# Encoder block on eight cores: row tiles 5 to 8 asked for later, a third buffer for attention sums from the start, and one slot order for all steps

### Which function is being tuned?

```python
h = rmsnorm(x, g)
z = h @ W_in                       # [pool-in | pool-gate | q | k | v | attn-gate | gate logits]
y_a = (multiscale_pool(a_in) * silu(a_gate)) @ W_a      # windows 2/4/8/16, mean minus token, linear map
att = dilated_attention(q, k, v)   # 3 groups of 8 heads: (window, dilation) = (128,1), (512,4), (2048,16)
y_b = (att * silu(b_gp)) @ W_b     # groups combined by their softmax denominators
x = x + (sigmoid(gA) * y_a + sigmoid(gB) * y_b) @ W_out
y = rmsnorm(x, final_gain)
```

### What was edited?

Row tiles 5 to 8 are asked for when weight piece 4 has landed, not piece 3; there are four buffers `xrow` instead of two, the tiles are cast after the evictions of the queries, and the squares go ahead of the evictions of turned tiles. The projection `u` waits for each folded piece `wfe` alone. `LEAD = 0`, so the later steps' order holds from step 0 on. There are four `odb` buffers, of which slots below 28 use three; the third lies where the masks of the second group are, so these are loaded and flipped in step 7 instead of step 1 and 2. The bank of a scale batch (`rb`) is freed after its first copy, and the other copies read SBUF.

```diff
@@ -119,13 +119,18 @@
 
 
 
-LEAD = 8
+LEAD = 0
 
 
 def buffer_of(u):
 
 
-    return (u - 32) % 3 if 32 <= u < 70 else u % 2
+
+    if u < 28:
+        return u % 3
+    if u < 32:
+        return (u + 1) % 2
+    return (0, 1, 3)[(u - 31) % 3] if u < 70 else u % 2
 
 
 def stores_before(u, k):
@@ -157,8 +162,10 @@
         out.append(("bd", now, p))
     if (now, p) in BATCH_AT:
         out.append(("rb", BATCH_AT[now, p]))
-    if now in (2, 12):
-        out.append(("fl", 1 if now == 2 else 2, p))
+    if now == 7 and p >= 2:
+        out += [("fl", 1, 2 * p - 4), ("fl", 1, 2 * p - 3)]
+    if now == 12:
+        out.append(("fl", 2, p))
     if (now, p) in COLUMNS_AT:
         out.append(("rc", COLUMNS_AT[now, p]))
     return out
@@ -315,6 +322,9 @@
                 self.mark(("e",) + key, ("td", "ta")[key[2]], free=key)
             elif key[0] == "wf":
                 self.mark(("wfe", key[1]), ("wfD", "wfA")[key[1] % 2], free=key)
+            elif key[0] == "rb" and key[1] in STEP_OF:
+                self.mark(("rbn", key[1]), "rbn", free=key)
+                self.mark(("rbe", key[1]), "rbe")
             elif key[0] in ("rb", "rc", "fl"):
                 self.mark((key[0] + "e",) + key[1:], key[0] + "e", free=key)
             else:
@@ -433,7 +443,7 @@
     crow = at("crow", STT + 12288, [40, 128], F32)
     identf = at("identf", IDB, [128, 128], F32)
 
-    xrow = [at(f"xrow{i}", KB + 12288 + 2048 * i, [128, D], BF16) for i in range(2)]
+    xrow = [at(f"xrow{i}", o, [128, D], BF16) for i, o in enumerate((KB + 12288, KB + 14336, QB + 4096, QB + 6144))]
     identb = at("identb", KB + 16384, [128, 128], BF16)
     sqx = at("sqx", PMB, [128, D], BF16)
     onesf = at("onesf", IDB + 512, [128, 128], F32)
@@ -445,7 +455,7 @@
     qb = [at(f"qb{i}", QB + 4096 * i, [128, 4, T], BF16) for i in range(2)]
     psb = [at(f"psb{i}", PSB + 2048 * i, [128, 2, T], BF16) for i in range(2)]
     pmb = [at(f"pmb{i}", PMB + 2048 * i, [128, 2, T], BF16) for i in range(2)]
-    odb = [at(f"odb{i}", o, [128, 2, T], F32) for i, o in enumerate((ODB, ODB + 4096, UR))]
+    odb = [at(f"odb{i}", o, [128, 2, T], F32) for i, o in enumerate((ODB, ODB + 4096, MASK + 4096, UR))]
     rb = [at(f"rb{i}", RB + 3072 * i, [128, 640], F32) for i in range(3)]
     ur = at("ur", UR, [128, 9, T], BF16)
     band = at("band", BAND, [128, 8, 144], BF16)
@@ -702,7 +712,7 @@
 
         def rows_in(g):
 
-            for k in range(3):
+            for k in range(4):
                 sp.wait_ge(("spd", k), 32 * stores_before((64, 64, 96)[g], k))
             r = (1, 4, 16)[g]
             for k in range(2):
@@ -777,10 +787,13 @@
                         rs_in(S + 2)
                 if (S, p + 1) in COLUMNS_AT:
                     columns_in(COLUMNS_AT[S, p + 1])
-                if S in (1, 11) and p == 2:
-                    if S == 11:
-                        sp.wait_ge("sq", len(SQUARES))
-                    mask_in(1 if S == 1 else 2)
+                if S == 7 and p == 0:
+                    for name in ("spl", "spd"):
+                        sp.wait_ge((name, 2), 32 * stores_before(28, 2))
+                    mask_in(1)
+                if S == 11 and p == 2:
+                    sp.wait_ge("sq", len(SQUARES))
+                    mask_in(2)
                 if S == 23 and p == 0:
                     sp.wait_ge(*K.at[("e",) + last_use[23]])
                 if S == 23 and p == 0:
@@ -912,11 +925,10 @@
                 t = key[2]
                 if kind == "v":
                     weight_ready(S, 0)
-                else:
-                    for kc in (6, 7):
-                        pe.wait_ge(*K.at["wfe", kc])
                 out = fill(key)
                 for dc in range(8):
+                    if kind == "u":
+                        pe.wait_ge(*K.at["wfe", dc])
                     ins = PE.matmul(out, lhsT=xtokens(S, t, dc),
                                     rhs=w[:, 2, dc, :] if kind == "v" else wai[:, dc, :], start=(dc == 0), stop=(dc == 7))
             elif kind == "k":
@@ -947,7 +959,7 @@
             pe.wait_ge("xrow", t + 1)
             out = fill(key)
             for dc in range(4 * i, 4 * i + 4):
-                ins = PE.matmul(out[:, 128 * (dc % 4):128 * (dc % 4) + 128], lhsT=xrow[t % 2][:, 128 * dc:128 * dc + 128],
+                ins = PE.matmul(out[:, 128 * (dc % 4):128 * (dc % 4) + 128], lhsT=xrow[t % 4][:, 128 * dc:128 * dc + 128],
                                 rhs=identb[:, :], start=True, stop=True)
             filled(ins, key)
 
@@ -1211,12 +1223,12 @@
                 else:
                     if u > 4 * LEAD:
                         straight(u - 1, 0)
-                    straight(u - 1, 1)
+                        straight(u - 1, 1)
                     scores(u, 0)
                     scores(u, 1)
                     if u > 4 * LEAD:
                         crossed(u - 1, 0)
-                    crossed(u - 1, 1)
+                        crossed(u - 1, 1)
                     for key in first_groups(S + 1, p) + second_groups(S + 1, p):
                         project(key)
         for half in range(2):
@@ -1410,13 +1422,16 @@
             ACT.dma_start(out=pd_d.ap()[8 * g:8 * g + 8, :], in_=pvx[8 * g:8 * g + 8, g, :]).then_inc(sem("pdw"), 16)
         for t in range(5):
             evac(("v", 0, t))
-        act.wait_ge(("stg0", 3), 16)
+        act.wait_ge(("stg0", 4), 16)
         rows(9)
         convert(5)
         for t in range(5, 9):
             square()
-            evac(("tr", t, 1))
+            if t > 6:
+                evac(("tr", t - 2, 1))
         root(2)
+        evac(("tr", 7, 1))
+        evac(("tr", 8, 1))
         rows(13)
         for kc in range(8):
             evac(("wf", kc))
@@ -1484,9 +1499,9 @@
 
             tile, name, value = row_of(t)
             dve.wait_ge(name, value)
-            if t >= 2:
-                dve.wait_ge(*K.at["tr", t - 2, 1])
-            DVE.tensor_copy(out=xrow[t % 2][:, :], in_=tile[:, :]).then_inc(sem("xrow"), 1)
+            if t >= 4:
+                dve.wait_ge(*K.at["tr", t - 4, 1])
+            DVE.tensor_copy(out=xrow[t % 4][:, :], in_=tile[:, :]).then_inc(sem("xrow"), 1)
 
         def diagonals(b):
 
@@ -1508,6 +1523,8 @@
             if b in STEP_OF:
                 S, lo = (0, 512 * b) if b < 2 else (STEP_OF[b], 128)
                 DVE.tensor_copy(out=rb[S % 3][:, lo:lo + n], in_=src[:, 0:n]).then_inc(sem("rbn"), 1)
+                dve.wait_ge(*K.at["rbn", b])
+                src = rb[S % 3][:, lo:lo + n]
                 if 1 <= b < 8:
                     if S >= 2:
                         dve.wait_ge(*K.at[("e",) + last_use[S - 2]])
@@ -1678,7 +1695,7 @@
             n = 4 * c + dc // 2
             if n == 0:
                 for name in ("spl", "spd"):
-                    dve.wait_ge((name, 2), 32 * stores_before(70, 2))
+                    dve.wait_ge((name, 3), 32 * stores_before(70, 3))
             dve.wait_ge(("xt", n % 2), 16 * (n // 2 + 1))
             dve.wait_ge(("r2", c % 2), 16 * (c // 2 + 1))
             if c >= 3:
@@ -1746,13 +1763,11 @@
                 convert(3)
             if key == ("k", 0, 2, 0):
                 convert(4)
-            if key in (("q", 0, 2), ("q", 0, 3)):
-                row_cast(key[2] + 3)
             if key == ("wf", 0):
                 diagonals(2)
             evac(key)
-            if key in (("tr", 5, 0), ("tr", 6, 0)):
-                row_cast(key[1] + 2)
+            if key[0] == "q":
+                row_cast(key[2] + 5)
         DVE.tensor_scalar_mul(out=psh[:, :], in0=ps_f[:, :], scalar1=0.5).then_inc(sem("psh"), 1)
         DVE.tensor_scalar_mul(out=hbias[:, :], in0=bg_f[:, :], scalar1=0.5).then_inc(sem("hbias"), 1)
         for S in range(NSTEP):
```

### What does the profiler show before the change?

One profiled execution on the slowest core, in us unless ns is written; L12 is line 12 of the kernel. 1 busy time (PEld: TensorE's weight loads), 2 busy tenths in 40 slices (PEclk: granted clock), 3 DMA queues, 4 the chain that ended last, 5 costly groups with the idle time before them and its releaser, 6 DMA issues.

```text
span 1384.0 us, 26276 instructions; the slowest of 8 cores (1372.2 to 1384.0 us)
## 1 busy us (share of the span) xinstructions
PE 1340.1 (97%) x8912; PEld 668.7 (48%) x8912; DVE 818.5 (59%) x1195; ACT 605.0 (44%) x844; POOL 370.1 (27%) x329
## 2 busy tenths in 40 slices
PE   6699999998999999999999999999999999999997
PEld 3344444444555555555555544444444444444443
DVE  4535555453555565555656578857575757584635
ACT  4355555553453343333333342244444444444445
POOL 1000222221123433211111106633333333333320
PEclk9899999999999999999999999999999999999999
DMA  9667766665587767778787679656564656554442
GB/s 260 149 140 167 194 166 165 157 172 128 107 175 161 160 130 151 134 127 149 128 160 128 107 172 220 163 178 175 155 187 154 184 159 182 161 144 133 143 144 92
DMA packets 160626, 216.69 MB, mean 157 GB/s; under 512 B 48830, under 2 KB 94407, under 8 KB 160368
## 3 DMA queue, kind: packets, MB, share of 16 engines
q1 hardware_dynamic: 116592, 141.18, 36.1%
q0 software_dynamic: 31536, 39.72, 20.8%
q10 hardware_dynamic: 12368, 34.11, 8.4%
HBM read 203.21 MB, written 50.94 MB: 184 GB/s over the span
## 4 chain that ended last, share of the span: by engine, by line
PE 87%; DMA 5%; SPq 2%; DVE 2%; issue 2%; ACT 1%; POOL 0%; ACTq 0%; DVEq 0%; POOLq 0%
PE p_pj L920 13%; PE p_pj L928 10%; PE p_st L1104 8%; PE p_od L1063 5%; PE p_pj L939 5%; PE p_pj L936 4%; PE p_pj L1104 4%; PE p_st L920 4%; PE p_st L1115 4%; PE p_st L1126 4%; PE p_od L1104 3%; PE p_st L1015 3%; PE p_st L1048 3%; PE p_st L939 2%; PE p_pj L1015 2%; DMA s_stgf<-w_in 2%
## 5 line engine op out<-in xcount | busy, mean ns | idle before, releaser
L1353 ACT ACTIVATE s_psb<-p_st 128x1024 bf16<-128x1024 f32 x192 | 182.5, 985 | 257.4 <-PE p_st L1048 143.1
L928 PE MATMUL p_pj<-s_xnb,s_ws 128*128 128x320 bf16 (+2 forms) x992 | 165.4, 315 | 0.3
L920 PE MATMUL p_pj<-s_ws,s_xnb 128*128 128x512 bf16 x688 | 162.9, 383 | 0.0
L1904 POOL TENSOR_TENSOR s_merged<-s_mg 128x512 bf16<-128x512 f32 x64 | 84.9, 1327 | 268.2 <-DVE s_mg L1698 246.9
L1640 DVE TENSOR_TENSOR s_pmb<-s_psb,s_masks 128x1024 bf16<-128x1024 bf16 x128 | 88.9, 694 | 93.6 <-ACT s_psb L1353 93.1
L1914 POOL TENSOR_TENSOR s_o<-s_o,s_o 128x512 f32<-128x512 f32 x60 | 106.1, 1768 | 81.1 <-DMA s_o<-o_scr 76.5
L1649 DVE COPY s_odb<-p_od 128x1024 f32<-128x1024 f32 x96 | 117.1, 1220 | 15.5 <-PE p_od L1063 10.0
L928 PEld LDWEIGHTS p_pj<-s_xnb,s_ws 128*128 128x128 bf16 x992 | 93.9, 97 | 66.8 <-issue 3.6
L1873 POOL TENSOR_SCALAR s_ws<-s_stg,s_cst 128x512 bf16<-128x512 f32 x48 | 77.7, 1629 | 177.8 <-DMA s_stg<-w_in 177.8
L1063 PE MATMUL p_od<-s_pmb,s_va 64*128 64x192 bf16 (+2 forms) x1920 | 107.6, 227 | 9.9 <-DVE s_pmb L1640 6.7
L1541 DVE TENSOR_TENSOR s_kb<-p_pj,s_rb 128x320 bf16<-128x320 f32 (+2 forms) x124 | 65.4, 528 | 56.1 <-PE p_pj L928 56.1
(11 more groups left out here) (263 smaller groups left out, 2191.5 us busy)
## 6 DMA issues: line engine op xcount, KB each, us to landing
o_scr<-s_odb SPq DMA_DIRECT2D x192, 128.0 KB, 3.9
s_o<-o_scr SPq DMA_DIRECT2D x90, 256.0 KB, 5.9
s_rowb<-x ACTq DMA_DIRECT2D x38, 512.0 KB, 10.2
s_xt<-x_nat SPq DMA_DIRECT2D x32, 512.0 KB, 5.5
s_xnb<-x_res POOLq DMA_DIRECT2D x48, 320.0 KB, 6.5
s_xres<-x SPq DMA_DIRECT2D x28, 512.0 KB, 5.1
out<-s_xres SPq DMA_DIRECT2D x28, 512.0 KB, 3.0
s_stg<-w_in ACTq DMA_DIRECT2D x12, 1024.0 KB, 12.1
```

Source lines behind the costliest of these rows:

```text
L920: ins = PE.matmul(out, lhsT=xtokens(S, t, dc), rhs=w[:, 2, dc, :] if kind == "v" else wai[:, dc, :], start=(dc == 0), stop=(dc == 7))
L928: ins = PE.matmul(out[:, 0:n], lhsT=w[:, 0, dc, 128 * p:128 * p + 128], rhs=x[:, dc, c0:c0 + n], start=(dc == 0), stop=(dc == 7))
L1353: ACT.activation(out=psb[n % 2][:, :, 0:m], in_=st_of(u, half)[:, :, 0:m], func=AF.Exp, scale=0.125).then_inc(sem("exp"), 1)
L1904: POOL.tensor_tensor(out=merged[c % 2][:, oc, :], in0=mg[m % 2][:, 0, :], in1=mg[m % 2][:, 1, :], op=ALU.add).then_inc(sem("mrg"), 1)
```

### How long did it take before?

| | |
|---|---|
| median of 3 runs | 1384.93 us (1384.42 to 1384.96) |
| the profiled execution | 1385.01 us, span of its slowest core 1384.0 us |
| spans of the cores | 1372.2 to 1384.0 us |
| busy share | PE 97%, VectorE 59%, ScalarE 44%, GpSimd 27% |
| chain that ended last | PE 87%, DMA 5%, VectorE 2%, SyncE's queue 2%, issue 2%, ScalarE 1% |

### What happened to the run time?

Run time went down by 0.70%.

The changed kernel takes 1374.98 us (median of 5 runs, 1374.57 to 1378.48) against 1384.42 us for the kernel before (5 runs, 1382.03 to 1384.96): a ratio of 0.9930, 95% interval 0.9918 to 0.9942. Measured a second time beside other runs of the kernel before, it took 1372.05 us against 1382.59 us, a ratio of 0.9916 (0.9899 to 0.9934). It is 9 to 11 us faster. In some executions of several of these kernels two or more cores ran a stretch at a lower granted clock (0.81 in one trace) and the time was 10 to 250 us longer; ratios and intervals leave out nearly all of these. The spans of its cores are 1362.1 to 1374.3 us, those of before 1372.2 to 1384.0 us.

A forecast was written before the change was run, and what follows sets the result against it. TensorE was taken to set the time through steps 0 to 7, busy nearly throughout from 80 to 250 us. Sum: 1384.9 - 10 (order) - 5 (opening) + 2 (banks) = about 1372 us; predicted 1371.5, range 1364 to 1379.

The forecast's parts named there:

- The order saves time in each slot: Steps 0 to 7: running both halves together cuts short matmuls from 1.54 to 1.21 us in 31 slots, about 10 us.
- Two banks instead of four: Projections: scale batch fills wait for the queries' eviction, half a microsecond, eight times; with other short waits 2 us added.
- The opening: Before the first queries: last weight piece lands 4 to 5 us sooner, mixed-input projection begins sooner; 5 us saved.
- The stalls near 252 and 325 us: Two stalls at these times in the kernel hang on transfers and should stay.
- The third buffer and the mask load: Three buffers for the sums leave evictions unhindered; the later mask load has over two slots to land; no size given.
- The strongest other side: Each of 32 slots waits 0.5 us or more, later row tiles cancel weights' gain: about 1390 us; chance of slower 0.05.

### Why was the prediction right, and which of its terms were off?

The forecast was faster, 1371.5 us in a range of 1364 to 1379 us. Both measurements, 1374.98 and 1372.05 us, lie in it, 9 to 11 us under the kernel before where 13 were summed.

**The main cause.** Two parts make the gain, and they add. The new opening alone, put into the kernel before, makes it 4.5 us faster (1378.1 against 1382.6 us). The new slot order makes the first 32 slots 7.9 us shorter on the median core: with the order alone put back they took 293.3 us instead of 285.4, and the kernel 1381.7 us; 1.6 us of that is what the rest of the change costs when the order is old (291.7 us before), so against the kernel before the slots gained 6.3 us. Within the slots that is a gross gain of 11.7 us in 22 slots, less about 6 us in ten others that wait for a PSUM bank or took over the flips (the turning of the masks on TensorE).

**The order saves time in each slot: right, undersized.** The forecast took 1.54 - 1.21 = 0.33 us for each of 31 slots from the durations of the short matmuls. A plain slot went from 8.91 to 8.48 us, 0.43 us, and back to 8.91 when the old order was put back alone. The durations of the short matmuls held to the hundredth. The other 0.1 us is at the border to the projections: eight projection matmuls right behind the 64-row matmuls take 1.83 us, others 1.73 us, and a slot has one such group instead of two. The Trainium skill's page "TensorEngine Tiling (Array Packing)", section "Key Properties", says that changing the tiling mode drains TensorE; that fits the 0.1 us, though no run here separates a drain from other costs at that boundary.

**Two banks instead of four: the mechanism was right, its size was the step that failed.** The forecast named the wait of a scale batch (the matmuls that spread the row scales) for the eviction of the queries just ended, half a microsecond, eight times, and then entered 2 us. Its own product is 4 us. The trace has ten such waits of 0.69 us, 6.9 us: seven for scale batches, as these steps have seven and not eight, two for the flips that the change moved into step 7, one for the columns. With these moved ahead of the queries the waits for the eviction of the queries were gone, the scale slots fell from 10.32 to 9.57 us, the floor of the 32 slots (the fastest core of each slot, added up) from 283.3 to 279.0 us, and the kernel took 1365.9 us. The Trainium skill's page "Perfetto Trace Analysis", section "Optimization Strategy", says that a gap that keeps its size and returns through a stretch can mean that SBUF or PSUM is short of buffers; by that rule, the trace agrees, ten times 0.69 us for one bank.

**The sum came nearer than its terms, which is luck in part.** Taken slot by slot, 31 times 0.43 us is 13.3 us where the forecast had 10; the floor of the slots fell by 5.4 to 5.9 us only, so that the rest of the change cost some 7.5 to 8 us where it had 2 (an estimate from these numbers), 6.9 of them the ten waits. An order 3 us too small and a price 5 to 6 us too small lie on opposite sides of the sum.

**The opening: right.** Forecast 5 us; the first slot begins 5.4 us sooner on the median core, 4.0 on the slowest, and the part alone is worth 4.5 us. The reason given held too: the last weight piece lands sooner (converted at 41.13 us, not 46.88, on the slowest core, and on the median core 7.0 us sooner in one trace and 3.8 in the other, where 4 to 5 were forecast) once four row tiles of 512 KB no longer travel beside it, and with the opening put back alone it was converted at 47.11 us and TensorE stood 7.34 us again. Part of the gain is the clock: in the kernel before, after the idle stretch of 7.76 us, the queries ran at a granted clock of 0.53,

```profile
49.00:55.00 6.00, 5.32 (x14) 1.94 (x15) 0.69 (x1) 1.47 (x3) 0.00 (x0) 0.53 0.95 179
```

near the lower of the two levels (1.2 GHz), and in the changed kernel, with 0.36 us of idle ahead, at the full one:

```profile
43.00:51.00 8.00, 7.64 (x40) 3.51 (x38) 2.96 (x5) 1.84 (x4) 0.06 (x1) 1.00 1.06 241
51.00:60.00 9.00, 3.07 (x28) 1.78 (x25) 4.63 (x8) 4.63 (x10) 0.00 (x0) 0.76 0.63 133
```

(Columns: stretch, its length, busy us of PE, PEld, VectorE, ScalarE and GpSimd with counts, clock, DMA share, GB/s; the first is the kernel before.) The first 16 matmuls took 3.61 us instead of 6.04. The idle time moved into the stretch from 51 to 60 us, where TensorE waits for the late row tiles (a wait of 3.8 us and one of 1.2 us), and the clock falls there.

**The stalls near 252 and 325 us, said to hang on transfers, should stay: right in the main, under another name.** In the kernel before they cost its slowest core 6.7 us of waits on masked exponentials:

```profile
PE p_od L1063 <- DVE s_pmb L1640: 6.7, 3, 4.0
```

With the new order no core has such a wait in the first 32 slots, in any trace. The late transfers are still there, and TensorE meets them a little further on, where it wants a bank that ScalarE has yet to empty. Core 7 in the second trace of the changed kernel, the wait:

```profile
PE p_pj L940 <- ACT s_apb L1334: 2.7, 1, 2.7
```

and the chain of waits before it:

```profile
289.63 6.07 DMA rs_res<-s_prow
...
300.15 7.91 DMA ap_scr<-s_apb
```

The same two transfers stand before the stall near 325 us of the kernel before, 6.64 and 8.06 us there. Slot 26 took 13.10 us here, 11.45 us at worst in the first trace, and 14.57 us in the kernel before. What the 32 slots of a core lost beyond the floor (us) does not sort by the order:

| kernel (one trace each) | order | median core | worst core |
|---|---|---|---|
| before | old | 2.5 | 9.9 |
| before, with the new opening | old | 1.2 | 6.2 |
| changed, old order put back | old | 1.4 | 2.5 |
| changed | new | 1.5 | 4.0 |
| changed, second time | new | 2.0 | 3.8 |
| changed, two buffers | new | 1.8 | 2.7 |
| changed, batches ahead of the queries | new | 3.8 | 9.6 |

The 9.9 us of the kernel before stand in one core of one trace, and the new order too has a trace with 9.6. So no gain from the order in these stalls is shown. The slowest core of the first trace of the changed kernel lost 8.5 us to another late spill, in slots 64 to 95; the second trace of the same kernel had 0.6 us of that.

**The third buffer and the mask load: right that they are harmless.** With two buffers the kernel took 1369.7 us and the 32 slots 285.0 us, against 1372.05 and 285.3. The mask arrived in time; only the bank wait ahead of its flips was missed. Another cost was not in the forecast: the copies of a scale batch that now read SBUF, to free its bank early, take 2.63 us instead of 2.29. With the old order put back TensorE waited 0.4 to 0.7 us for that in five slots.

**The strongest other side** was that each of the 32 slots waits half a microsecond or more, and that the later row tiles delay the beginning by what the weights gain. Ten slots did, and the other 22 became shorter. On the slowest core the row tiles took back some 4 us, half of the 5.7 us of the sooner start and the 2.4 us of the faster matmuls.

### What carries over to other kernels?

When a loop is given fewer banks, walk through its slots with the rotation in hand: the wait appears where a short group (here 0.42 us) stands between a long one and the next user of its bank, and moving the user up by one place takes it away. Count such waits with the list of slots and enter their product in the sum. Where many first transfers are under way together, ask for them in the order in which TensorE wants the data. Compare slot by slot on all cores: the slowest core's span alone mixes the change with late transfers that hit a different core each time. When a wait vanishes from the list, look for the same transfer under another wait before it is counted as a gain.

### What did the runs show of the hardware?

- Eight projection matmuls take 1.83 us in the chain of waits right behind 64-row matmuls and 1.73 us behind other projection matmuls, in both kernels.
- A slot that meets no late transfer repeats to 0.01 us over cores and kernels (8.91, 8.48, 9.88, 10.32 us), so the effect of 0.43 us in a slot can be read from one trace although the kernel's time scatters by 2 to 4 us.
- One piece of a queue's work can be slow by itself: SyncE's queue needed 5.88 us to issue one load that it otherwise issues in 0.43 us (the two issues ahead of it), and a spill of 128 KB that lands after 3.9 us in the median needed 13.43 us.
- The gain of the later row tiles is not the same on each core: in the second trace of the changed kernel core 6 converted its last weight piece only at 48.52 us, core 4 at 38.26 us.
